# Three activation stores of a decoder layer, issued from ScalarE's DMA queue in place of SyncE's

## The diff under test

ScalarE's program issues the store of the normed input (`sc_z`) right after the second half of the input affine, and each output store right after the half of the last affine that produced it, behind a wait for `y_aff`. SyncE's program loses these three stores and the waits ahead of them. Sizes, addresses, the semaphores that the stores raise and the list of steps stay.

```diff
     def act_f(n):
         act_affine("n_", n, 1, hb, xt, "ln_in_g", "ln_in_b")
+        ACT.dma_start(out=sc_z[n % 2], in_=xt[:].rearrange("p a b -> p (a b)")).then_inc(S["d_zs"], 16)
         yield
...
+    def act_out(n, h):
+
+        ACT.wait_ge(S["y_aff"], 8 * n + 4 * h + 4)
+        if n == NCH - 1:
+            ACT.wait_ge(S[f"d_out{h}"], 16 * n)
+        ACT.dma_start(out=outT_v[:, 4 * h:4 * h + 4, n * NT:(n + 1) * NT],
+                      in_=R[n % 2][:, 4 * h:4 * h + 4, :]).then_inc(S[f"d_out{h}"], 16)
+
     def act_z(n):
         r = R[n % 2]
         act_rstd("y_", n, y_t)
         yield
         act_affine("y_", n, 0, r, r, "ln3_g", "ln3_b")
+        act_out(n, 0)
         yield
         yield
         act_affine("y_", n, 1, r, r, "ln3_g", "ln3_b")
+        act_out(n, 1)
         yield
         yield
...
     def sp_f(n):
         for _ in range(7):
             yield
-        SP.wait_ge(S["n_nrm"], 2 * (n + 1))
-        SP.dma_start(out=sc_z[n % 2], in_=xt[:].rearrange("p a b -> p (a b)")).then_inc(S["d_zs"], 16)
...
-    def sp_out(n, h):
-        SP.wait_ge(S["y_aff"], 8 * n + 4 * h + 4)
-        if n == NCH - 1:
-            SP.wait_ge(S[f"d_out{h}"], 16 * n)
-        SP.dma_start(out=outT_v[:, 4 * h:4 * h + 4, n * NT:(n + 1) * NT],
-                     in_=R[n % 2][:, 4 * h:4 * h + 4, :]).then_inc(S[f"d_out{h}"], 16)
-
     def sp_z(n):
-        yield
-        yield
-        sp_out(n, 0)
-        yield
-        yield
-        sp_out(n, 1)
-        yield
+        for _ in range(5):
+            yield
```

## What the kernel has to compute

```
h = layer_norm(x, ln_in)                       # x: 16 x 2048 x 1024
z = h @ w_in                                   # 1024 -> 1536
y = concat(rms_norm(s5(z[:512])), rms_norm(rglru(z[512:1024], gate=z[1024:])))
h = layer_norm(ALPHA * h + y @ w_mix_out)
h = layer_norm(ALPHA * h + cross_attention(h, layer_norm(mem)))   # 4 heads, 256 memory tokens
ff = square(relu(h @ w_ff1)) @ w_ff2           # 1024 -> 4096 -> 1024
h = layer_norm(ALPHA * h + ff)                 # the output
```

## Baseline

| | |
|---|---|
| median of 3 runs | 2142.42 us |
| lowest run | 2141.93 us |
| time of the profiled execution | 2141.25 us |
| its span on the slowest core (core 2) | 2139.7 us |
| spans of the 8 cores | 2126.7 to 2139.7 us |
| mean granted TensorE clock, core 2 | 0.927 |
| busy: TensorE / VectorE / ScalarE / GpSimd | 1771.5 / 1377.6 / 1116.2 / 381.3 us |
| share of the chain that ended last: TensorE / VectorE / DMA / ScalarE | 60 / 12 / 10 / 7% |
| DMA moved | 377.06 MB, mean 176 GB/s |

### Its profile

The page is one execution under the profiler, slowest core; times in us unless marked ns, Lnnn a source line. Parts: engine busy times, 40 slices in busy tenths (PEclk is TensorE's granted clock), DMA queues, the critical chain, the costliest instruction groups (busy, mean ns, idle before and its releaser), DMA issues.

```text
span 2139.7 us, 30032 instructions; the slowest of 8 cores (2126.7 to 2139.7 us)
## 1 busy us (share of the span) xinstructions
PE 1771.5 (83%) x9378; PEld 844.3 (39%) x9548; DVE 1377.6 (64%) x2215; ACT 1116.2 (52%) x1745; POOL 381.3 (18%) x484
## 2 busy tenths in 40 slices
PE   2455576588869899999898989899999999899895
PEld 1252233234424344444443444344444444344342
DVE  6527458654848568766887487758785778444523
ACT  6705456444545457645755466645754575344412
POOL 0201041013111131104101410131111311110100
PEclk7756887799989999999999999999999999999998
DMA  8453877677868564466545654575455553532541
GB/s 185 123 79 110 209 191 189 149 209 245 233 156 239 198 206 169 177 198 221 186 156 169 226 198 149 182 238 184 140 202 194 202 191 136 202 133 96 171 149 59
DMA packets 87146, 377.06 MB, mean 176 GB/s; under 512 B 23504, under 2 KB 23760, under 8 KB 52560
## 3 DMA queue, kind: packets, MB, share of 16 engines
q1 hardware_dynamic: 74336, 335.53, 45.8%
q0 software_dynamic: 12656, 39.60, 10.6%
HBM read 328.89 MB, written 68.16 MB: 186 GB/s over the span
## 4 chain that ended last, share of the span: by engine, by line
PE 60%; DVE 12%; DMA 10%; ACT 7%; issue 6%; POOL 3%; SPq 1%; DVEq 0%; ACTq 0%; POOLq 0%
PE bank L426 32%; PE bank L646 18%; DMA UG<-U 3%; PE bank L357 2%; POOL UG L1559 2%; DVE R L867 2%; DMA R<-sc_z 2%; ACT R L1263 2%; PE bank L475 2%; PE bank L397 1%; PE bank L353 1%; DMA xt<-xT 1%; DVE R L862 1%; ACT rl L1477 1%; DMA ring<-w_ff2b 1%
## 5 line engine op out<-in xcount | busy, mean ns | idle before, releaser
L426 PE MATMUL bank<-h2b,ring 128*128 128x512 bf16 x1995 | 458.8, 385 | 43.2 <-ACT rl L1477 31.7
L646 PE MATMUL bank<-ffb,ring 128*128 128x512 bf16 x1995 | 453.8, 381 | 11.3 <-DVE ffb L1121 6.3
L1572 POOL TENSOR_SCALAR R<-R,vecs 128x512 f32<-128x512 f32 x192 | 221.4, 1165 | 875.2 <-ACT h2b L1263 408.4
L426 PEld LDWEIGHTS bank<-h2b,ring 128*128 128x128 bf16 x2048 | 201.1, 99 | 288.7 <-issue 63.9
L646 PEld LDWEIGHTS bank<-ffb,ring 128*128 128x128 bf16 x2048 | 200.5, 98 | 250.9 <-issue 14.9
L1121 DVE TENSOR_TENSOR ffb<-rl 128x512 bf16<-128x512 f32 x256 | 172.5, 692 | 169.2 <-ACT rl L1477 167.6
L426 PE MATMUL bank<-ba,ring 128*128 128x512 bf16 x1000 | 228.9, 383 | 13.3 <-ACT ba L1263 9.5
L1477 ACT ACTIVATE rl<-bank 128x512 f32<-128x512 f32 x256 | 148.1, 595 | 167.1 <-PE bank L426 153.5
L426 PE MATMUL bank<-hb,ring 128*128 128x512 bf16 x752 | 176.9, 390 | 39.1 <-ACT hb L1263 31.7
L1060 DVE SCALAR_TENSOR_TENSOR R<-R,bank 128x512 f32<-128x512 f32 x128 | 85.8, 684 | 132.2 <-PE bank L426 74.7
L1413 ACT ACTIVATE bb<-R 128x1024 bf16<-128x1024 f32 x64 | 67.4, 1054 | 175.0 <-DVE R L1060 175.0
(11 more groups left out here) (249 smaller groups left out, 2661.8 us busy)
## 6 DMA issues: line engine op xcount, KB each, us to landing
ring<-bf_ff1a SPq DMA_DIRECT2D x28, 1024.0 KB, 6.1
ring<-bf_ff2a SPq DMA_DIRECT2D x28, 1024.0 KB, 6.2
ring<-bf_ff1b SPq DMA_DIRECT2D x28, 1024.0 KB, 5.3
ring<-bf_ff2b SPq DMA_DIRECT2D x28, 1024.0 KB, 6.8
ring<-sc_c SPq DMA_DIRECT2D x28, 896.0 KB, 5.5
ring<-bf_in SPq DMA_DIRECT2D x21, 1024.0 KB, 5.5
xt<-xT SPq DMA_DIRECT2D x16, 1024.0 KB, 10.6
sc_z<-xt SPq DMA_DIRECT2D x8, 2048.0 KB, 11.7
```

Of the source, the lines that this page charges most:

```text
L426: ins = PE.matmul(b[:], w[:, m % 4, kt, :], rhs(kt), start=kt == 0, stop=kt == 7)
L646: ins = PE.matmul(b[:], w[:, m % 2, kt, :], ffb[:, kt, :], start=kt == 0, stop=kt == 15)
L1572: POOL.tensor_scalar(out=r[:, kt, :], in0=r[:, kt, :], scalar1=vc(gname, kt), scalar2=vc(bname, kt), op0=ALU.mult, op1=ALU.add).then_inc(S ...
```

## Timing with the edit

Change in run time: +0.7%.

The kernel took 2156.72 us (median of 4 runs, 2154.35 to 2163.0) against 2142.95 us before (median of 4). The ratio is 1.007, 95% interval 1.0042 to 1.0098: slower by about 14 us.

A forecast was written before the change was run, and what follows sets the result against it. The prediction took TensorE to bound the kernel (60% of the chain that ended last, ScalarE 7%). It summed 2142.4 + 6 (ScalarE's delay on the chain) - 2 (SyncE's freed waits) = about 2146 us, range 2134 to 2162 us.

The forecast's parts named there:

- the store of the normed input: On ScalarE after the input affine: delays the input projection's first evictions by 0.4 us, 3 us over 8 chunks.
- SyncE's freed waits: SyncE's 127 us of waits for other engines: at most about 5 us can come back, 1 or 2 expected.
- a loss through the relu behind the affines: TensorE waits for the feed-forward relu behind ScalarE's affines: roughly half of 11 to 13 us on the chain, plus 6 us.
- what an output store costs ScalarE: Each issue 0.39 us, 9 us for 24 stores; 16 output stores also lose 0.1 us overlap or little more, 2 to 4 us.
- what share of it is on the path: Roughly half of ScalarE's added 11 to 13 us ends on the chain through affines and relu: plus 6 us.
- The other side: Loads behind SyncE's stores and waits start earlier, land sooner, also the residual's; issues hide in ScalarE's idle time: about 2136 us.

## Afterwards

### Why the direction was right and the size too small

The forecast was about 2146 us, 4 us slower, in a range from 2134 to 2162 us. Its mechanism held: no gain from SyncE's freed waits, a loss through the relu behind the affines. The loss was three times as large.

**The main cause.** The kernel became 14 us slower (ratio 1.007, interval 1.0042 to 1.0098) because each output store on ScalarE's queue stands behind a wait for ScalarE's own last affine, in front of the relu for which TensorE waits. Before, the relu started 0.705 us after the last affine had started; with the stores moved it started 1.41 us after. That is later by 0.705 us (the same number by chance), fourteen times, 9.9 us (10.5 with three positions that were slower), and TensorE's waits for this relu rose from 29.6 to 40.2 us. With the output stores alone moved the ratio was 1.0067; with the same stores on the same queue, but issued a step or two later in ScalarE's program, it was 0.9965 (0.9931 to 1.0) and the waits were back at 29.7 us.

**What the 0.705 us is made of.** With the wait alone, and no store, the gap was 1.00 us: the wait makes 0.30 us of it. The other 0.41 us comes with the issue (0.38 us), and it is exposed only behind the wait. A small store at the same place without a wait was issued 0.11 us after the first of the four affines had started and left the gap at 0.705 us. The Trainium skill, on the page "Perfetto Trace Analysis", section "DVE / Act Engine Instruction", says that the sequencer pushes an instruction into a wait queue and is then ready to decode the next. This trace agrees: the store of the normed input, the fourth affine's successor in the program, was issued at 1197.77 us, when the first affine had run since 1197.66.

**The rest of the loss goes with the clock.** Lined up by TensorE's weight loads, the seven stretches around the last norms grew by 12.4 us, not 10.5. TensorE stood at the lower clock level (0.5 of full speed, 1.2 GHz) for 23.6 us in them, where it had been 17.6: 6.0 us at half speed are 3.0 us of work. In one of them, TensorE's timeline, core 4 after and core 2 before, and the granted clock of that stretch (columns after the window: its us, then busy us and instructions of TensorE, its weight loads, VectorE, ScalarE and GpSimd, then the clock, DMA share, GB/s):

```profile
1149.34 9.83 PE L426 MATMUL bank<-h2b,ring 128*128 128x512 bf16 x32 [3.22 <-ACT rl L1478]
```

```profile
1146.59 6.85 PE L426 MATMUL bank<-h2b,ring 128*128 128x512 bf16 x31 [2.43 <-ACT rl L1477]
```

```profile
1142.00:1153.00 11.00, 7.78 (x29) 3.02 (x27) 6.87 (x6) 4.61 (x7) 0.00 (x0) 0.78 0.53 191
```

```profile
1139.00:1158.00 19.00, 14.36 (x66) 6.32 (x66) 12.37 (x11) 11.58 (x17) 0.00 (x0) 1.00 0.52 187
```

TensorE's idle time ahead of the matmuls was 3.22 us instead of 2.43, and 32 matmuls behind it took 9.83 us where 31 had taken 6.85 (the granted clock was 0.78 over 11 us after, and 1.00 over 19 us before). 10.5 + 3.0 is 1 us more than the 12.4 measured; with only the wait, 14 x 0.30 + 2.3 = 6.5 us against 6.8 measured. In the two kernels whose relus were not late, the stretches grew by 0.9 and 1.4 us with 1.2 and 2.6 us more at half speed, worth 0.6 and 1.3 us. What link of the chain gives the 1 us back was not looked for, and no run held the clock fixed: that the late relu brings the lower clock, and not something else that moves with it, is argued from these rows.

**Right: SyncE's freed waits are worth nothing.** The prediction said that SyncE's 127 us of waits and issues were no loss, because TensorE waited only 4.9 us for ring loads in the whole span, and put 1 to 2 us on it. The 4.9 us were one core's, the lowest; as a mean over the cores TensorE's waits for those loads were 8.4 us before and 7.2 us after. SyncE's waits for a free ring slot grew by 69 us in the largest row alone: the limit of a load was the slot, not the queue. And 43.4 us of the 127 stood at the end of the program, behind the last weight load, where no load could have gone out earlier. The page "DMA: Bandwidth & Descriptors" of the Trainium skill, section "Issuing engines are not separate DMA queues", says that starting DMAs from several engines saves only the sequencer's time for starting them. That agrees: moving the stores bought SyncE issue time that nobody lacked.

**Mis-sized: what an output store costs ScalarE.** The prediction took 0.39 us of issue and an overlap lost of 0.1 us, 0.49 us in all. The issue was right (0.38). The overlap was read rightly too: the relu had started 0.1 us before the affines ended. What had no term is the time that ScalarE stands idle between the end of its affine and the next instruction, once there is a wait: 0.20 us with the wait alone, which with the lost 0.1 us makes the 0.30. Another 0.03 us came with the issue (0.41 - 0.38). So an output store cost 0.705 us and not 0.49.

**Mis-sized: what share of it is on the path.** This is the larger error. The prediction took half, 6 us of 11 to 13. Of the 16 output stores, 14 had a relu behind them, and their cost was on the path all fourteen times: the row of TensorE's waits for the relu counts 14 and grew by 10.6 us, as much as ScalarE's delay of 10.5 us. The last chunk's two stores have no relu behind them and cost nothing: the time from TensorE's last weight load to the end was 19.7 us before and is 19.5 us after, as a mean over the cores. That the 11 to 13 us of ScalarE's time lie near the 10.5 measured is luck: 0.2 us too little for each output store, and 3 us for the stores of the normed input, which cost nothing.

**Wrong, but small: the store of the normed input.** It was given 3 us of ScalarE's time, ahead of the projection's evictions. It cost nothing, since it has no wait and its issue ran under the affines (0.705 us from the last affine to the next instruction, before and after).

**Left out: the clock.** A longer idle time of TensorE in each of these stretches was foreseen; the 3 us of slower matmuls behind it were not.

**The other side did not come.** Issues hidden in idle time and loads that land sooner were to give 2136 us. The first of these is true for stores without a wait or at another place, and then took away the loss; a gain beyond that was not shown. A small one is not shut out either. On the chain that ended last, the loads of the residual made 37 us before, 31 with all stores moved and 26 with the output stores issued later, as means over the cores of one trace each; but before they lay between 23 and 65 us by core.

### What to carry to other kernels

ScalarE's queue ran ahead of its arithmetic here, so a store issued there behind four affines cost nothing (0.705 us to the next instruction with and without it) as long as it didn't wait for ScalarE's own last result; with such a wait, the wait and the issue both landed in front of what came next (1.41 us). Before a store moves to the engine that produced its data, look at what that engine does next and who waits for it, and put the store where the engine waits for somebody else anyway. Waits on a queue that feeds a full prefetch ring are no gain to be had: look at the consumer's waits for the loads, on all cores and not on one (4.9 to 10.5 us here).

### What the hardware showed that was not expected

A wait of ScalarE for its own activation, with nothing else added, moved the next activation's start by 0.30 us (0.705 to 1.00 us), the same at all fourteen positions and on all 8 cores. The wait together with one issue moved it by 0.705 us, but by 0.98 us at two of the fourteen positions (the first halves of the third and the sixth chunk), on every core alike, when all stores were moved; with only the output stores moved those two positions showed 0.705 as well. Why two positions pay 0.28 us more stays open.
